# A streamed weight path with more landing places and a bound on the transfers in flight

### Which function is being tuned?

```python
h = h + 0.5 * swiglu(rmsnorm(h, ffn_norm[0, 0]), w_gu, w_down)     # D = 1024, D_FF = 2816, SEQ = 512
h = h + rg_lru_block(rmsnorm(h, mix_norm[0]), ...)                 # x branch: conv + gated recurrence; y branch: gelu
h = h + 0.5 * swiglu(...)                                          # "ffn(0)" in the kernel
k_band, v_band, valid = shared_kv(h, kv_norm, w_kv, pos)
h = h + 0.5 * swiglu(...)                                          # "ffn(1)"
h = h + swa_sink_attention(rmsnorm(h, mix_norm[1]), k_band, v_band, valid, ...)   # window of two chunks of 64
h = h + 0.5 * swiglu(...)                                          # "ffn(2)"
return rmsnorm(h, final_norm)
```

### Which lines change?

It touches where and when weight transfers are issued, and some of the work around the gates of the recurrence.

- A new place `late` (below `late_tab`), open after block YB[4]; `sq` opens after YB[6] instead of after the output projection; `tail` and `silu` open after the last gate block instead of after OUT and FFN[0] + 6.
- To make those places free, the gelu gate is written to `po`, the y products go to `products` and `sqs`, and the first squares go to `products`. The tables for attention overlay the `late` place and load from ffn(1) on.
- The doubled sums `sqd` are gone: TensorE forms the sums of 64 tokens with two pairs of matmuls on half the rows.
- `split_block` first runs all products with the head and then those with the rest, so it waits for the rest later.
- From block FFN[1] = 162 on, block b is issued only when block b - 4 has landed whole.

```diff
-SUMS = [2, 6, 10, 14]
+SUMS = [2, 4, 6, 8]
+LATE_TABLES_BEHIND = FFN[1] + 16
-              "head": [(BAND_SPLITS[-1], N_BLOCKS)] * 3, "third": [(GATE[-1], N_BLOCKS)], "norms": [(XB[DT - 1], KV)], "sq": [(OUT + DT - 1, N_BLOCKS)],
-              "tail": [(OUT, FFN[0] + 36)], "silu": [(FFN[0] + 6, FFN[0] + GU_BLOCKS + 8)]} | {
+              "head": [(BAND_SPLITS[-1], N_BLOCKS)] * 3, "third": [(GATE[-1], N_BLOCKS)], "late": [(YB[4], FFN[1] + 12)], "norms": [(XB[DT - 1], KV)], "sq": [(YB[6], N_BLOCKS)],
+              "silu": [(GATE[-1], FFN[0] + GU_BLOCKS + 8)], "tail": [(GATE[-1], FFN[0] + 38)]} | {
...
+IN_FLIGHT, IN_FLIGHT_FROM = 4, FFN[1]
...
-        gate_tok = sq[:, :, :].rearrange("p a s -> p (a s)")
-        y_f32 = sq[:, :, :].rearrange("p a (t s) -> p (a t) s", s=BAND)
+        gate_tok = po
+        y_of = [products[:, 2 * S:3 * S + 2 * BAND].rearrange("p (k t) -> p k t", t=BAND), sqs]
+        y_tiles = [y_of[k // 6][:, k % 6, :] for k in range(DT)]
+        first_stream_sq = products[:, 0:D].rearrange("p (k t) -> p k t", t=BAND)
...
+                elif place == "late":
+                    sp.wait_ge(y_kept, 3)
                 elif place == "sq":
-                    sp.wait_ge(w_used, OUT + DT)
+                    sp.wait_ge(w_used, YB[-1] + 1)
                 elif place == "silu":
-                    sp.wait_ge(own_summed, SUMS[0])
+                    sp.wait_ge(y_product, 3)
+
+            def wait_ahead_landed(b):
+                if b >= IN_FLIGHT_FROM:
+                    ahead = b - IN_FLIGHT - (b - IN_FLIGHT in SECONDS)
+                    sp.wait_ge(raw_loaded[PLACE[ahead]], 16 * LOADS[ahead])
             def load_two(b):
+                wait_ahead_landed(b)
                 wait_left_by_mixer(b)
                 wait_left_by_mixer(b + 1)
...
             def load(b):
+                wait_ahead_landed(b)
                 wait_left_by_mixer(b)
...
+                if p == 0 and i == HEADS_KEPT:
+                    nc.scalar.activation(warm[:, 6:7], ones[:, 0:1], ACT.Silu)
...
-                if steps == 2:
-                    dve.wait_ge(own_summed, SUMS[p] - 2 * steps + half * steps + 1)
-                    nc.vector.tensor_scalar(sqd[:, half, :, :], ...).then_inc(own_summed, 1)
...
             def split_block(b, n_k, k0, banks, cols, ready):
-                pe.wait_ge(band_w_rest, BAND_SPLITS.index(b) + 1)
...
+                pe.wait_ge(band_w_rounded, BAND_SPLITS.index(b) + 1)
                 for k in range(k0, k0 + n_k):
                     if ready is not None:
                         ready(k)
                     for n, dst in enumerate(banks):
-                        at = ((k - k0) * groups + n) * cols
-                        for i, w in enumerate((band_head(b), band_rest(b))):
-                            nc.tensor.matmul(dst[:, 0:cols], band_x_hi[:, k, :], w[:, at:at + cols],
-                                             start=(k == 0 and i == 0), stop=False)
+                        nc.tensor.matmul(dst[:, 0:cols], band_x_hi[:, k, :], band_head(b)[:, columns_of(k, n)],
+                                         start=(k == 0), stop=False)
                     for n, dst in enumerate(banks):
-                        at = ((k - k0) * groups + n) * cols
-                        mm = nc.tensor.matmul(dst[:, 0:cols], band_x_lo[:, k, :], band_head(b)[:, at:at + cols],
+                        mm = nc.tensor.matmul(dst[:, 0:cols], band_x_lo[:, k, :], band_head(b)[:, columns_of(k, n)],
+                                              start=False, stop=False)
+                mm.then_inc(band_head_used, 1)
+                pe.wait_ge(band_w_rest, BAND_SPLITS.index(b) + 1)
+                for k in range(k0, k0 + n_k):
+                    for n, dst in enumerate(banks):
+                        mm = nc.tensor.matmul(dst[:, 0:cols], band_x_hi[:, k, :], band_rest(b)[:, columns_of(k, n)],
                                               start=False, stop=(k == DT - 1))
                 mm.then_inc(w_used, 1)
...
```

More of the change, by code:

```diff
@@ L297, in trunk_program @@
             raw_third = sb("raw_third", [P, BLK], where=part)
-            late_tab = sb("late_tab", [P, T_END - T_EARLY], where=part)
+            raw_late = sb("raw_late", [P, BLK], where=part)
             products = sb("products", [P, FT * BAND], where=part)
             sqs = sb("sqs", [P, 2, BAND], where=part)
-            sqd = sb("sqd", [P, 2, 2, CHUNK], where=part)
+            after_small = taken[0]
+            assert address["asq"] <= after_small and address["raw_head"] == address["lru_x"]
+        taken[0] = overlaid
+        with ExitStack() as part:
+            sb("before_late", [P, 31 * BLK], where=part)
+            late_tab = sb("late_tab", [P, T_END - T_EARLY], where=part)
             k_dup = sb("k_dup", [P, KV_HEADS, 2, HEAD], where=part)
@@ L304, in trunk_program @@
             score_scale = sb("score_scale", [P, 2], where=part)
-            after_small = taken[0]
-            assert address["asq"] <= after_small and address["raw_head"] == address["lru_x"]
+            assert address["late_tab"] == address["raw_late"] == address["lru_r"]
         taken[0] = overlaid
@@ L360, in raw @@
                 return raw_third[:, :]
+            if name == "late":
+                return raw_late[:, :]
             return {"hg": raw_hg, "act": raw_act, "first": raw_first, "more": raw_more, "head": raw_head}[name][:, n, :]
@@ L421, in trunk_program @@
         band_w_rest = sem("band_w_rest")
+        band_head_used = sem("band_head_used")
         band_x_rounded = sem("band_x_rounded")
@@ L532, in band_rest @@
                 at = address["raw_ring"] + (int(name[-1]) + n * RING) * BLK
-            elif name == "third":
-                at = address["raw_third"]
+            elif name in ("third", "late"):
+                at = address["raw_" + name]
             elif name == "tail":
@@ L838, in round_band_weights @@
                 if n >= HEADS_KEPT:
-                    act.wait_ge(w_used, BAND_SPLITS[n - HEADS_KEPT] + 1)
+                    act.wait_ge(band_head_used, n - HEADS_KEPT + 1)
+                    act.wait_ge(band_w_rest, n - HEADS_KEPT + 1)
                 else:
@@ L884, in squares @@
                     act.wait_ge(w_used, max(b for b in range(N_BLOCKS) if PLACE[b] == ("silu", 0)) + 1)
-                nc.scalar.activation(stream_sq[:, tiles, 0:tokens], h_band[:, tiles, BAND - tokens:BAND],
+                nc.scalar.activation((stream_sq if p else first_stream_sq)[:, tiles, 0:tokens],
+                                     h_band[:, tiles, BAND - tokens:BAND],
                                      ACT.Square).then_inc(own_squared, 1)
@@ L900, in drain_gates @@
                                          scale=column).then_inc(g_drained, 1)
+                copies = {end + TURN_BEHIND + 1: c for end, c in ends.items()}
+                if f == 0:
+                    behind_tail = max(n for n in range(N_BLOCKS) if PLACE[n] == ("tail", 0)) + 1
+                    copies = {max(b, behind_tail) if c == TAIL_TILE * P // S else b: c for b, c in copies.items()}
                 def turned_products(b):
-                    if b - TURN_BEHIND - 1 in ends:
-                        c = ends[b - TURN_BEHIND - 1]
+                    if b in copies:
+                        c = copies[b]
                         n, cols = N_CHUNKS * f + c, CHUNKS[c][1]
@@ L926, in ffn @@
                         drain_gates(b)
+                    if f == 1 and b == LATE_TABLES_BEHIND:
+                        act.wait_ge(w_used, max(n for n in range(N_BLOCKS) if PLACE[n] == ("late", 0)) + 1)
+                        act.dma_start(late_tab[:, :], tables[:, T_EARLY:T_END]).then_inc(late_tables_loaded, 16)
                     turned_products(b)
@@ L930, in ffn @@
                     turned_products(PROJ[p][0] + i)
-                    if f == 0 and i == 5:
-                        act.wait_ge(w_used, BAND_SPLITS[-1] + 1)
-                        act.dma_start(late_tab[:, :], tables[:, T_EARLY:T_END]).then_inc(late_tables_loaded, 16)
                     if f == 1 and i == 13:
@@ L1204, in product @@
                     dve.wait_ge(lru_scanned, tiles.stop)
-                nc.vector.tensor_tensor(y_f32[:, tiles, :], y_cols[:, tiles, :] if piece < 3 else scanned(piece),
+                y_out = y_of[1][:, :, :] if piece == 3 else y_of[0][:, tiles, :]
+                nc.vector.tensor_tensor(y_out, y_cols[:, tiles, :] if piece < 3 else scanned(piece),
                                         bank[6 + half][:, at:at + 2 * BAND].rearrange("p (k t) -> p k t", t=BAND),
@@ L1269, in sum_squares @@
                 tokens = PROJ[p][2]
-                steps = 1 if p == 0 else 2
                 dve.wait_ge(own_squared, 2 * p + half + 1)
-                nc.vector.tensor_reduce(sqs[:, half, 0:tokens], stream_sq[:, 4 * half:4 * half + 4, 0:tokens]
-                                        .rearrange("p k t -> p t k"), AX_X, ALU.add).then_inc(own_summed, 1)
```

(31 more changed lines are left out.)

### Where does the old version spend its time?

One profiled execution on the slowest core, in us unless ns is written; L12 is line 12 of the kernel. 1 busy time (PEld: TensorE's weight loads), 2 busy tenths in 40 slices (PEclk: granted clock), 3 DMA queues, 4 the chain that ended last, 5 costly groups with the idle time before them and its releaser, 6 DMA issues.

```text
span 763.8 us, 8143 instructions; the slowest of 8 cores (758.8 to 763.8 us)
## 1 busy us (share of the span) xinstructions
PE 744.7 (98%) x3206; PEld 509.0 (67%) x3206; DVE 317.2 (42%) x430; ACT 257.0 (34%) x346; POOL 175.4 (23%) x84
## 2 busy tenths in 40 slices
PE   8999999999999999999999999899999999999976
PEld 7888788888888888888887445677643343643422
DVE  5675213344211433434668967888212121421101
ACT  5643223232212232334432993777200000320001
POOL 0154454435443544443422000000001000000000
PEclk9999999999999999999999999999999999999998
DMA  8994433232323230001495999999999999999993
GB/s 255 321 328 152 136 113 107 84 111 84 109 89 105 88 106 28 1 1 56 133 336 202 299 324 299 331 343 341 328 340 340 333 333 343 338 330 339 338 340 99
DMA packets 35797, 165.76 MB, mean 217 GB/s; under 512 B 4912, under 2 KB 5296, under 8 KB 25392
## 3 DMA queue, kind: packets, MB, share of 16 engines
q1 hardware_dynamic: 34800, 164.77, 65.4%
q10 hardware_dynamic: 960, 0.47, 0.3%
HBM read 164.96 MB, written 0.26 MB: 216 GB/s over the span
## 4 chain that ended last, share of the span: by engine, by line
PE 89%; DMA 6%; DVE 3%; ACT 1%; issue 1%; SPq 0%; DVEq 0%; ACTq 0%
PE bank L1486 17%; PE bank L1488 16%; PE bank L1487 16%; PE bank L1571 9%; PE bank L1596 9%; PE bank L1583 5%; DMA raw_act<-weights_dram 5%; PE bank L1610 4%; PE bank L1646 4%; PE bank L1614 2%; DVE rounded_view L1239 1%; PE bank L1684 1%; PE bank L1526 1%; PE bank L1530 1%; PE bank L1534 1%; PE bank L1686 1%
## 5 line engine op out<-in xcount | busy, mean ns | idle before, releaser
L1486 PE MATMUL bank<-hg_hi,w_hi 128*128 128x512 f32 x384 | 149.9, 390 | 0.0
L1488 PE MATMUL bank<-hg_hi,w_lo 128*128 128x512 f32 x384 | 149.4, 389 | 0.0
L1487 PE MATMUL bank<-hg_lo,w_hi 128*128 128x512 f32 x384 | 149.4, 389 | 0.0
L524 POOL TENSOR_TENSOR w_lo<-raw_early,w_hi 128x1024 fp32r<-128x1024 f32 x30 | 74.3, 2478 | 133.3 <-ACT w_hi L682 133.3
L524 POOL TENSOR_TENSOR w_lo<-raw_first,w_hi 128x1024 fp32r<-128x1024 f32 (+1 forms) x30 | 69.8, 2327 | 85.8 <-ACT w_hi L682 85.8
L1487 PEld LDWEIGHTS bank<-hg_lo,w_hi 128*128 128x128 f32 x384 | 72.1, 188 | 15.3 <-issue 0.2
L1486 PEld LDWEIGHTS bank<-hg_hi,w_hi 128*128 128x128 f32 x384 | 72.1, 188 | 15.1 <-issue 0.2
L1488 PEld LDWEIGHTS bank<-hg_hi,w_lo 128*128 128x128 f32 x384 | 72.1, 188 | 15.0
L1037 DVE TENSOR_TENSOR tmp<-bank,norms 128x512 f32<-128x512 f32 x44 | 30.0, 690 | 108.0 <-PE bank L1488 108.0
L1486 PE MATMUL bank<-act_hi,w_hi 128*128 128x512 f32 x176 | 68.6, 390 | 0.4 <-DVE act_lo L1106 0.4
L652 POOL TENSOR_TENSOR rs<-mean_sq,minus_half 128x1 f32<-128x1 f32 x6 | 4.7, 787 | 279.0 <-DVE mean_sq L1315 279.0
(11 more groups left out here) (260 smaller groups left out, 1032.4 us busy)
## 6 DMA issues: line engine op xcount, KB each, us to landing
raw_early<-weights_dram SPq DMA_DIRECT2D x63, 512.0 KB, 11.4
raw_hg<-weights_dram SPq DMA_DIRECT2D x20, 1024.0 KB, 15.1
raw_act<-weights_dram SPq DMA_DIRECT2D x20, 1024.0 KB, 13.9
raw_ring<-weights_dram SPq DMA_DIRECT2D x15, 1024.0 KB, 13.1
raw_first<-weights_dram SPq DMA_DIRECT2D x22, 512.0 KB, 3.5
raw_early<-weights_dram SPq DMA_DIRECT2D x10, 1024.0 KB, 14.6
raw_more<-weights_dram SPq DMA_DIRECT2D x17, 512.0 KB, 8.0
h<-weights_dram SPq DMA_DIRECT2D x8, 1024.0 KB, 15.1
```

Source lines behind the costliest of these rows:

```text
L524: unit.tensor_tensor(lo[:, cols], raw(b)[:, cols], hi[:, cols].bitcast(F32), ALU.subtract).then_inc(done, 1)
L1486: nc.tensor.matmul(dst, hi, x_hi[:, k, :], start=(k == 0), stop=False)
L1487: nc.tensor.matmul(dst, hi, x_lo[:, k, :], start=False, stop=False)
L1488: mm = nc.tensor.matmul(dst, lo, x_hi[:, k, :], start=False, stop=(k == k_tiles - 1))
```

### How fast was the old version?

| | |
|---|---|
| time, median of 3 runs | 764.88 us (762.92 to 819.27) |
| the profiled execution's own time | 765.55 us |
| its span, slowest core (core 4) | 763.8 us (all cores 758.8 to 763.8) |
| PE busy | 744.7 us (98%) |
| DVE, ACT, POOL busy | 317.2, 257.0, 175.4 us |
| read from HBM | 164.96 MB, mean 216 GB/s over the span |

### What happened to the run time?

Change in run time: +2.6%.

The changed kernel took 785.27 us (median of 4 runs, 783.38 to 838.01). Against the kernel before the ratio is 1.026, with a 95% interval of 1.022 to 1.030: slower. The ratio is made of undisturbed runs alone, so it is not the quotient of the medians. The profiled execution took 783.38 us; its slowest core was core 2 with a span of 781.6 us (all cores 775.5 to 781.6).

What follows compares the result with a forecast made beforehand. It took TensorE (until about 730 us) and the weight stream, which wins at the end, as bounds. 764.9 - 1.5 (places) - 3 (landing order) = 760.4 us, with thinner-queue loss near zero; it predicted 760.5 us, range 756 to 767 us.

Steps and rivals of the forecast that it cites:

- the stream wins at the end: End of the kernel: TensorE waits for a transfer at 750.55 us, and the last bytes cannot come sooner than the stream carries them.
- the loss by a thinner queue: Blocks under the bound: with one pair left in flight about 1 us is spare, so a loss near zero.
- The strongest rival of the prediction: Blocks 162 to 311: spare too small, stream loses 4% over 235 us, 770 us; slower by over 2% had chance 0.04.
- The term of the places: Stretch of 450 to 460 us: new places fill idle stream time, 2.2 us there, of which 1.5 us is taken.
- the split order and the removed sums: In ffn(0): with the moved copies they save waits of TensorE, which are not what ends last; no gain counted.
- The term of the landing order: End of the kernel: four blocks in flight leave TensorE one or two blocks at the last landing; some 3 of 4.9 us go.

### Why was the prediction wrong?

**What made the kernel slower.** The bound on transfers in flight did. With the bound taken out alone the changed kernel took 761.38 us where the kernel before took 763.89 (ratio 0.9964, 0.995 to 0.9978); with it the ratio was 1.026 (1.022 to 1.030). The bound therefore costs 1.026 / 0.9964 = 1.030, or 22.7 us on 764.9. The rate of the weight stream accounts for nearly all of that: 149 blocks of 0.524 MB are under the bound, 78.1 MB, which take 232 us at the 337 GB/s of before and 253 us at the 309 GB/s with the bound, 21 us more. The old places do not protect from it: with the bound added to the kernel before and nothing else, the rate was 300 to 311 GB/s and the ratio 1.0093, on a chip with a granted clock of 0.81 in long stretches. On another such chip the changed kernel stood at 1.0064 with its bound and at 0.996 without it.

**What bounds the kernel.** The prediction said that the stream wins at the end, because TensorE last waits for a transfer and the DMA share is 1.00. That was right, and it is why the loss of rate went into the time: 21 of the 22.7 us.

**The failing step.** The prediction took the loss by a thinner queue for near zero: a small transfer took 2.1 us from issue to landing, 1 MB at 337 GB/s takes 3.1 us, so with one pair left in flight about 1 us would be spare. That 2.1 us was the time of the 128 KB store of the result at the very end, where the DMA share was 0.13 (755 to 764 us). What the bound waits for is another thing: a whole 1 MB transfer, with the next one already in the same queues. With the bound a 1 MB transfer took 6.5 to 7.6 us from issue to landing (560 to 700 us, median 7.1). Two of them are 6.2 us of data at 337 GB/s, so in place of the spare of 1 us there was a lack of about 0.9 us in each such round. As an estimate, two transfers per 7.1 us are 295 GB/s, near the 309 measured. What the 0.9 us are made of the runs do not show. The strongest rival of the prediction had the mechanism, but with a loss of 4% and 770 us; measured were 8% of the rate and 785 us. (Its 235 us for the stream under the bound are 233 by its own count of blocks, which changes nothing here.) It deserved far more weight: landing times of 11 to 32 us in 560 to 700 us of the kernel before (median 28.1, x 337 GB/s) say that some 18 blocks were in flight, and a bound of four is a large cut.

The Trainium skill, "DMA: Bandwidth & Descriptors", section "Why a DMA increments its semaphore by 16 and not by 1", says that up to 16 engines finish a transfer independently and that only the full count means that all data has landed. The trace is in keeping with it: with the bound the mean busy share of the 16 engines fell from 1.00 to between 0.94 and 0.96 on the eight cores (560 to 700 us), so engines stood empty for a part of the time. Whether they did so singly, while another still worked, or all together, this mean does not show. In slices of 2.5 us (600 to 700 us, DMA share in tenths, and GB/s) the share drops below 90% again and again after the change:

```profile
DMA  9999999989599899899996989898899999999978
GB/s 370 308 354 318 311 326 333 282 321 354 210 370 395 202 311 329 251 298 354 374 344 239 292 334 279 295 351 243 320 257 301 341 279 344 306 243 310 375 162 338
```

and in no slice of the kernel before:

```profile
DMA  9999999999999999999999999999999999999999
GB/s 344 303 357 324 333 293 313 364 352 323 347 336 349 351 338 344 364 311 334 357 344 315 347 331 331 351 344 344 329 324 339 351 344 320 292 331 328 329 349 326
```

An idle share of 4 to 6% is not the whole 8%; why the engines also moved less while they counted as busy was not found out.

**The depth.** With eight blocks instead of four the changed kernel stood at 0.9969 of the kernel before, and at 0.9966 without a bound on the same chip, where the bound of four added to the kernel before gave 1.0093. The granted clock was 0.81 there in long stretches. The rate with eight blocks on a core with a mean clock of 0.96 was 334 GB/s, against 331 without a bound. It is the depth that costs, not the wait; the time with eight blocks at full clock was not measured.

**The term of the places.** The prediction gave the new places 1.5 us, from the stretch of 450 to 460 us, and called the split order and the removed sums off the path that sets the end. With the bound out the whole rest of the change gained 0.36%, 2.8 us (1.7 to 3.8). The sign was right and the size low. On core 4 the stream moved 334 instead of 314 GB/s in 450 to 500 us, 1.0 MB more, or 3.0 us at 337. In the same stretch TensorE was busy for 49.34 instead of 47.75 us, since its waits for the split of the weights in ffn(0) are nearly gone (0.5 us in 450 to 560 us instead of 2.6). As places come free when TensorE has read them, the new places and the split order both work on the stream; which of them brought how much was not tried.

**The term of the landing order.** The prediction took 3 us from the end, as with the bound TensorE should have one or two blocks left after the last wait instead of five. On the slowest core of the changed kernel it had two. But core 6 still had five, and core 6 needed 14.6 us from its last wait to its end (761.85 to 776.4), against 13.1 before (748.06 to 761.2). Nor is the bound needed for fewer blocks: in the kernel before all eight cores had five left, and in the changed kernel with the bound taken out, at full clock, cores 2, 4, 6 and 7 had two and the others five. Core 4 of that run ended so:

```profile
742.59 1.94 PE L1614 MATMUL bank<-raw_act,products 128*64 128x512 f32 x8 [1.02 <-DMA raw_act<-weights_dram]
744.35 1.03 PE L1614 MATMUL bank<-sq,products 128*64 128x512 f32 x4
745.87 2.35 PE L1614 MATMUL bank<-raw_act,products 128*64 128x512 f32 x8 [0.49 <-DMA raw_act<-weights_dram]
```

What made the difference there is something else in the change, such as the new table, in which the last two blocks land in raw_act; it was not tried apart. The gain of 3 us by the bound is not shown. The bound on the last 16 blocks alone gave 0.9976 against 0.9966 without, on a chip where the stream did not end last, so that the size of the term stays open; it is small beside the 22.7 us.

### What carries over to other kernels?

Before a bound is put on the transfers in flight, take the landing times that the trace shows under load, times the rate: that is how much is in flight now, here some 18 blocks. A bound of eight blocks cost no rate that the runs could show (its time was measured at the lower clock alone), and a bound of four cost 8%. If a stream ends last, its rate is time, here 21 us for 8%. Size the depth by a run at the shallow and at the deep end, and time a bound apart from changes that feed the stream, since here a gain of 0.4% lay hidden under a loss of 3%.

### What did the runs show of the hardware?

The granted clock of the same program differed between chips. In 500 to 560 us it was 1.00 on all cores in the profiled executions at 761 to 785 us, and 0.81 on all cores in those on the two chips where the kernel before took 792 us. TensorE was busy for 59.4 to 60.0 of the 60 us on every core in both cases. Core 0 of the changed kernel without the bound, on the first of those chips:

```profile
500.00:560.00 60.00, 60.00 (x255) 49.51 (x255) 42.77 (x38) 38.41 (x43) 0.00 (x0) 0.81 0.96 304
...
720.00:740.00 20.00, 20.00 (x82) 6.56 (x82) 3.30 (x6) 1.15 (x3) 0.00 (x0) 0.81 1.01 347
```

That is neither of the two levels of 1.2 and 2.4 GHz but 0.81 of the upper one. The Trainium skill, "TensorE: Matmul & The Clock Gate", Part 1, tells of a limiter that holds a die at 13/16 of the clock, 0.8125, and the row has that value. It expects this for dense matmuls on all cores; the executions at 761 to 785 us, with all eight cores busy and a granted clock of 1.00, do not agree with that. The cost of the bound followed the clock: 3.0% at the full one and 0.9 to 1.0% at the lower one. There TensorE was busy for 36.86 to 40.00 us of 700 to 740 us with the bound, and at the full clock for 25.77 to 30.03 us, so it had less need of the stream.
